# VectorE instead of GpSimd for the gate products, the group sums and the feed-forwards' normalised tiles

## What was changed

The 16 gate products and 12 group additions of the first mixer and the 16 products with 1/rms of the two feed-forwards leave GpSimd's list and go into VectorE's: a gate product right behind its skip addition, a group addition one pair later, the eight products of a feed-forward right ahead of the eight low parts. GpSimd keeps its other additions.

```diff
 def vector_program():
+            def gated(k):
+                dve.wait_ge(sem("y"), k + 1)
+                dve.wait_ge(sem("zsilu"), k // GT + 1)
+                dve.tensor_tensor(tile(z_sb, k), tile(z_sb, k), tile(xs_sb, k), ALU.mult).then_inc(sem("gated"), 1)
+            def group_add(k):
+                g, j = divmod(k, GT)
+                if j:
+                    dve.wait_ge(sem("gsq"), k + 1)
+                    if j > 1:
+                        dve.wait_ge(sem("gadd"), (GT - 1) * g + j - 1)
+                    dve.tensor_tensor(tile(xs_sb, k - j), tile(xs_sb, k - j), tile(xs_sb, k), ALU.add).then_inc(sem("gadd"), 1)
+            def normed(n):
+                for k in range(KD):
+                    dve.tensor_tensor(tile(sq, k), tile(xT, k), rstd_sb[:, 0:S], ALU.mult).then_inc(sem("xn"), 1)
...
                     if h % 2:
                         pair_y(h // 2)
+                        gated(h // 2)
+                        if h > 1:
+                            group_add(h // 2 - 1)
+                group_add(XS_TILES - 1)
                 out_split(2 * OUT_REST[0])
                 out_split(2 * OUT_REST[0] + 1)
...
                         elif m == FIRST_UP - 4:
                             up_evict(m + 2)
+                            normed(n)
                             for k in range(KD):
                                 low_part(n, k, True)
                             up_evict(m + 3)
...
 def gpsimd_program():
-            for k in range(XS_TILES):
-                gated(k)
-                if k:
-                    group_add(k - 1)
-            group_add(XS_TILES - 1)
             square_adds(N_FFN0)
-            normed(N_FFN0)
             square_adds(N_MIX1)
             attn_cosines()
             square_adds(N_FFN1)
-            normed(N_FFN1)
```

More of the change, by code:

```diff
@@ L2277, in square_adds @@
                     pool.tensor_tensor(tile(sq, into), tile(sq, into), tile(sq, of), ALU.add).then_inc(sem("sumP"), 1)
[L2279 to L2298, removed]
             def y_residual(layer):
```

## The program it belongs to

```python
def ssd_mixer(xn, ...):                       # 2048 inner channels, 32 heads, 4 groups
    ...
    y = y_diag + y_off + xs * d_skip.reshape(G, R)[:, :, None]
    y = y.reshape(b, s, SSD_D_INNER)
    yg = (y * jax.nn.silu(z)).reshape(b, s, G, SSD_D_INNER // G)
    yg = rmsnorm(yg, 1.0).reshape(b, s, SSD_D_INNER) * norm_g
    return yg.astype(xn.dtype) @ out_w

def conv_ffn(xn, up_w, conv_w, conv_b, down_w):   # 2 * 2816 channels up
    h = causal_dwconv(xn @ up_w, conv_w, conv_b)
    g, u = h[..., :D_FF], h[..., D_FF:]
    return (jax.nn.silu(g) * u) @ down_w

def first_block(x, ...):
    for i in range(DEPTH):
        h = rmsnorm(x, norm_mix_g[i])
        x = x + (ssd_mixer(h, ...) if i % 2 == 0 else diff_attention(h, ...))
        h = rmsnorm(x, norm_ffn_g[i])
        x = x + conv_ffn(h, ...)
```

## Where the time went without the edit

| what | before |
|---|---|
| median of three runs | 1139.09 us |
| the profiled execution's own time; its span | 1139.51 us; 1138.2 us |
| TensorE busy | 1052.4 us (92%) |
| VectorE busy | 849.0 us (75%) |
| ScalarE busy | 680.3 us (60%) |
| GpSimd busy | 71.8 us (6%), 92 instructions |
| mean granted clock | 0.977 |

### Profiler output for the unedited kernel

The page is one execution under the profiler, slowest core; times in us unless marked ns, Lnnn a source line. Parts: engine busy times, 40 slices in busy tenths (PEclk is TensorE's granted clock), DMA queues, the critical chain, the costliest instruction groups (busy, mean ns, idle before and its releaser), DMA issues.

```text
span 1138.2 us, 21392 instructions
## 1 busy us (share of the span) xinstructions
PE 1052.4 (92%) x8373; PEld 991.5 (87%) x8373; DVE 849.0 (75%) x1745; ACT 680.3 (60%) x1329; POOL 71.8 (6%) x92
## 2 busy tenths in 40 slices
PE   4999989699999999988899999998999998999996
PEld 3999867598999999877798999998988887898885
DVE  5998767668998897765658998887656666746664
ACT  5667664557555556665557655555647664647662
POOL 0000112212000001110103000000000001000001
PEclk9999989999999999998899999999999999999998
DMA  7454323236877764433235887765334324434300
GB/s 312 146 203 168 121 75 111 75 112 241 293 291 267 259 223 149 151 110 111 75 112 208 343 316 271 265 214 182 113 112 149 109 78 153 149 111 149 106 8 37
DMA packets 51091, 190.02 MB, mean 167 GB/s; under 512 B 3888, under 2 KB 28720, under 8 KB 30128
## 3 DMA queue, kind: packets, MB, share of 16 engines
q1 hardware_dynamic: 50992, 188.66, 46.4%
HBM read 187.59 MB, written 1.05 MB: 166 GB/s over the span
## 4 chain that ended last, share of the span: by engine, by line
PE 70%; issue 14%; DVE 10%; ACT 4%; POOL 2%; DMA 0%; POOLq 0%; ACTq 0%; DVEq 0%
PE bank L640 68%; DVE w_lo L1639 3%; PE bank L1042 1%; ACT w_hi L1148 1%; DVE arena L1896 1%; POOL arena L2292 1%; POOL arena L2283 1%; DVE arena L2251 1%; DVE h_lo L1671 1%; DVE sq L1645 1%; DVE h_lo L1653 1%; ACT arena L1414 0%; DVE xT L2255 0%; DMA xT<-x 0%; DVE arena L1872 0%
## 5 line engine op out<-in xcount | busy, mean ns | idle before, releaser
L640 PE MATMUL bank<-h_hi,w_hi 128*128 128x256 f32 x1544 | 445.2, 288 | 9.7 <-ACT h_hi L1166 8.3
L640 PE MATMUL bank<-h_hi,w_lo 128*128 128x256 f32 x1544 | 439.2, 284 | 9.5 <-DVE w_lo L1639 9.5
L640 PE MATMUL bank<-h_lo,w_hi 128*128 128x256 f32 x1544 | 439.9, 285 | 1.1 <-DVE h_lo L1671 0.9
L1639 DVE TENSOR_TENSOR w_lo<-raw_sb,w_hi 128x1024 fp32r<-128x1024 f32 (+1 forms) x297 | 360.0, 1222 | 91.5 <-ACT w_hi L1148 90.9
L1148 ACT ACTIVATE w_hi<-raw_sb 128x1024 fp32r<-128x1024 f32 (+1 forms) x297 | 309.6, 1051 | 74.5 <-PE bank L640 74.4
L640 PEld LDWEIGHTS bank<-h_hi,w_hi 128*128 128x128 f32 x1544 | 296.4, 192 | 25.0 <-issue 19.6
L640 PEld LDWEIGHTS bank<-h_hi,w_lo 128*128 128x128 f32 x1544 | 296.2, 192 | 10.2 <-DVE w_lo L1639 10.2
L640 PEld LDWEIGHTS bank<-h_lo,w_hi 128*128 128x128 f32 x1544 | 296.0, 192 | 2.0 <-DVE h_lo L1671 1.3
L640 PE MATMUL bank<-g_hi,w_hi 128*128 128x256 f32 x672 | 193.6, 288 | 16.6 <-DVE g_lo L1692 7.6
L640 PE MATMUL bank<-g_hi,w_lo 128*128 128x256 f32 x672 | 191.4, 285 | 0.0
L640 PE MATMUL bank<-g_lo,w_hi 128*128 128x256 f32 x672 | 191.4, 285 | 0.0
(11 more groups left out here) (193 smaller groups left out, 1171.9 us busy)
## 6 DMA issues: line engine op xcount, KB each, us to landing
raw_sb<-w_up SPq DMA_DIRECT2D x44, 1024.0 KB, 4.8
arena<-w_ada SPq DMA_DIRECT2D x24, 1024.0 KB, 6.5
raw_sb<-w_down SPq DMA_DIRECT2D x22, 1024.0 KB, 4.9
raw_sb<-w_ssd_in SPq DMA_DIRECT2D x20, 1024.0 KB, 4.8
raw_sb<-w_qz SPq DMA_DIRECT2D x20, 1024.0 KB, 4.8
raw_sb<-w_ssd_out SPq DMA_DIRECT2D x8, 1024.0 KB, 4.8
raw_sb<-w_attn_in SPq DMA_DIRECT2D x8, 1024.0 KB, 4.8
raw_sb<-w_out SPq DMA_DIRECT2D x32, 256.0 KB, 3.6
```

The source lines that it names most:

```text
L640: return pe.matmul(out, lhsT, rhs, start=start, stop=stop, skip_group_check=True)
L1639: dve.tensor_tensor(lo_of(v), raw_of(v), hi_of(v).bitcast(F32), ALU.subtract).then_inc(sem("wlo"), 1)
```

## Measured

Slower: a run takes 0.57% more time than it did.

| what | before | after |
|---|---|---|
| median of five runs each | 1139.09 us (1137.38 to 1141.79) | 1145.84 us (1144.29 to 1146.55) |
| ratio after to before | | 1.0057, 95% interval 1.0040 to 1.0075 |
| span of the profiled execution | 1138.2 us | 1144.5 us |
| busy: TensorE, VectorE, ScalarE, GpSimd | 1052.4, 849.0, 680.3, 71.8 us | 1052.9, 856.7, 679.6, 34.8 us |
| mean granted clock | 0.977 | 0.974 |

The account below looks back on a forecast made before the run. TensorE was taken to bound the kernel, waiting on VectorE's chain in the feed-forwards. Feed-forwards 5.4 - 1.8 = +3.6 us and scan +0.5 us summed to +4 us, so 1143 us, range 1138.5 to 1149.

Parts of the forecast that it names:

- the likeliest case: Whole kernel: time within 0.5% of the time before, chance 0.55, against 0.37 slower and 0.08 faster by over 0.5%.
- the sum of +4 us: Whole kernel: +3.6 us net in the two feed-forwards and +0.5 us in the scan, giving 1143 us.
- the scan's term: Scan: 28 operations add 9.3 us to VectorE, but TensorE seldom waits there, so the kernel loses only +0.5 us.
- VectorE has idle tenths there and gets cheaper without GpSimd beside it: Scan: 9.3 us of added operations fall in some 100 us with idle tenths, and VectorE's own work gets cheaper.
- the strongest way to a slower kernel: Scan: the 9.3 us delay decay products TensorE needs, about half shows, with a longer low-clock stretch, making 1149 us.
- The eight products of a feed-forward: Feed-forwards, in the chain TensorE waits for: eight products at 0.33 us cost 2.7 us each, 5.4 us in both.
- two taps of the convolution: Feed-forwards, first pair of taps: without GpSimd beside it about 0.9 us comes back in each, 1.8 us in all.
- the +3.6 us of the forecast: Both feed-forwards together: 5.4 us for the products less 1.8 us back from the taps.
- The last group addition ahead of the splits at the end of the scan: End of the scan: it waits for ScalarE's square, costing up to 1 us; shorter gate products and faster splits return half.

## Afterwards

### Why the prediction was right in its range and off in one term

- **The forecast was 1143 us, 1138.5 to 1149 us, with no clear difference as the likeliest case (0.55) and slower by over 0.5% at 0.37.** Measured were 1145.84 us and a ratio of 1.0057 (1.0040 to 1.0075). The time lies in the range, and the sum of +4 us had the right sign; the likeliest case, a change within 0.5%, did not come, though the interval reaches below 0.5%. That the sum came near is in part luck: it is short by 3.2 us in the scan and too high by over 1 us in the feed-forwards.
- **The main cause of the outcome is the place of the mixer's operations.** The gate product and the group addition stand ahead of the next heads' differences of decays in VectorE's list, and these differences now start 1.19 us instead of 0.39 us behind the skip addition. ScalarE's exponentials and then TensorE wait for them. The two also stand ahead of the low parts of the out-projection's operands. From 120 to 216 us TensorE's waits grew by 1.5 us for an exponential (5.3 to 6.8), 2.2 us for these low parts (1.6 to 3.8) and 0.8 us for skip additions (1.4 to 2.2). With the mixer's operations alone on VectorE the kernel takes 1.0041 of the time before; with the whole change but these 28 operations (16 gate products, 12 group additions; the last two stay at the end) behind the differences and the low parts, TensorE's shift (the start of the same matmul less that in the kernel before) grows from 133 to 218 us by 0.10 us instead of 4.25 us, and the ratio is 1.0026 (1.0017 to 1.0035) instead of 1.0057.
- **The step that failed is the scan's term, forecast at +0.5 us and measured at +3.7 us** (from 133 to 263 us in the trace; +4.1 us by the medians with the mixer's part alone). It was argued that VectorE has idle tenths there and gets cheaper without GpSimd beside it. Both are true: from a skip addition to the second pair of differences behind it VectorE needs only 0.12 us more (2.37 instead of 2.25 us), with two operations more. But an idle share says nothing on the order within a head. The forecast named this case, decay products that come late and a longer stretch at the low clock, but only as the strongest way to a slower kernel, at 1149 us.
- **About 1.3 us of the scan's loss are TensorE's clock.** With the waits grown by then to 2.9 us of shift, the changed kernel was granted half speed from 212.3 us for 3.4 us, at the start of a stretch that TensorE fills with matmuls: 13 of them ran in 2 us instead of 18, and the shift went from 2.65 us at the first of them to 3.99 us. The kernel before and the one with the operations behind the differences keep the full clock there; the one with the mixer's part alone does not.
- **The eight products of a feed-forward were forecast at 2.7 us, less 0.9 us for two taps of the convolution that no longer meet GpSimd: +1.8 us in each of the two.** At the wait for the low parts TensorE's shift grew by 1.71 us in the first and 1.67 us in the second. The products took 2.68 us, and the taps 1.00 us instead of 1.82. With GpSimd in addition making as many operations of the same shape on a tile that nobody reads, the kernel took 1.0157 of the time before instead of 1.0057, and two-input operations of VectorE showed 0.96 us against 0.42 us, so the contention is shown and not only argued.
- **What the forecast left out is that a delay can be paid back by the clock.** In the first feed-forward 1.50 of the 1.71 us came back by 283 us: the half-speed stretch of 3.4 us, which before came behind the wait for a weight part (the low part of a unit of weights), now lies between two waits, and the wait behind it fell from 2.0 to 0.7 us. In the second the stretch came behind both waits, the second wait stayed at 2.0 us, and nothing was given back. With the feed-forwards' products alone on VectorE the kernel measured 1.0009 (0.9999 to 1.0018), less than the +3.6 us of the forecast; in its trace the stretch lies between the waits in both feed-forwards, and both gave back 1.5 us. The two parts alone, 1.0041 and 1.0009, add up to 1.0050 against 1.0057 together. So the forecast of each wait was right and the step from a wait to the time was not. Why the clock falls ahead of the weight part's wait in some executions and behind it in others is open.
- **The last group addition ahead of the splits at the end of the scan was forecast at up to 1 us, half of it given back.** TensorE's start behind it shifted by 0.10 us (from 3.99 to 4.09), and 0.65 us was given back by 263 us. The shorter splits (low parts; 1.43 us for four instead of 2.95) made up for part of it. With the other operations of the scan moved behind the differences, the same place cost 1.0 us, of which 0.7 us was given back, much as forecast; so the term is small in the changed kernel beside a scan that is already late, and how much each of the two does wasn't separated.
- **About 1 us of the trace's loss is not explained.** From 133 us to the end the shift grew by 6.57 us (6.75 us by the medians); 3.70 us are the scan with the out-projection, 0.21 and 1.67 us the two feed-forwards around their waits. Another 0.95 us came between the two feed-forwards, 0.42 us of it in the first 20 us; its cause is open.

### What to carry to other kernels

When work moves to an engine that has idle time, look for the first instruction behind its new place that another engine waits for: in an in-order list, the distance from the last input to that instruction counts, not the idle share. Put the moved work behind it, but not so far that its own reader begins to wait: with the group additions one head later, TensorE waited 2.1 us for one of them at once. And read what the engine that got rid of the work had been slowing down: GpSimd's 44 operations on SBUF operands had made VectorE's own two-input operations longer, so VectorE's busy time grew by 7.7 us only, though 28 of these operations alone kept it busy for 11.8 us.

### What the runs showed of the hardware

- VectorE's operations with two inputs in SBUF take longer while GpSimd works on operands in SBUF. Before the change a 128x128 product with two SBUF inputs lasted 0.82 us, from 137.93 to 138.75 us, while GpSimd's addition ended at 138.61 us; without GpSimd it takes 0.34 us. The differences with one input in a bank took 0.60 us for two in both cases. With GpSimd made busy on a tile that nobody reads, a 128x256 addition with two SBUF inputs took 0.96 us against 0.42 us, and a product with one input in a bank kept its 0.41 us.
- With TensorE 2.9 us later in the scan, a half-speed stretch of 3.4 us appeared at 212 us, where TensorE had full work; in the first feed-forward a longer wait went with a stretch between two waits, which shortened the second from 2.0 to 0.7 us. The profiled executions had 51.3 us at half speed before, 58.4 us with the change and 48.1 us with the feed-forwards' part alone. The last one is also the shortest (span 1135.6 us), though its median over all runs is above that of the kernel before: single executions differ in number and place of such stretches of 3.4 us (the one with the mixer's part alone was 2 us above its median), and so comparisons below 2 us need the medians.
